# Router: the rows of token tile 3 are turned ahead of the first logits

### Which function is being tuned?

```python
m = rmsnorm(h, g_moe[i]).reshape(B * S, D)
ids, wts = hierarchical_route(m, w_router_g[i], b_router_g[i], w_router_e[i], b_router_e[i])
h = h + moe_dispatch(m, ids, wts, w_e_gate[i], w_e_up[i], w_e_down[i]).reshape(B, S, D)

def hierarchical_route(xf, w_rg, b_rg, w_re, b_re):
    g_logits = (xf @ w_rg).astype(jnp.float32)      # 8 groups
    g_prob = jax.nn.softmax(g_logits, axis=-1)
    ...
    e_logits = (xf @ w_re).astype(jnp.float32).reshape(N, N_GROUPS, EXPERTS_PER_GROUP)
    ...
    _, e_local = lax.top_k(e_prob + e_bias, TOPK)   # 2 of 8 experts
```

### What does the change do?

The call that turns tile 3 stands directly behind that of tile 2, ahead of the logits of tiles 0 and 1. Nothing else is changed; banks, waits and the other engines' programs are as before.

```diff
@@ -1977,9 +1977,9 @@
             turn_second(0)
             turn_second(1)
             turn_second(2)
+            turn_second(3)
             route(0)
             route(1)
-            turn_second(3)
             route(2)
             route(3)
```

### What did one profiled run look like?

One profiled execution on the slowest core, in us unless ns is written; L12 is line 12 of the kernel. 1 busy time (PEld: TensorE's weight loads), 2 busy tenths in 40 slices (PEclk: granted clock), 3 DMA queues, 4 the chain that ended last, 5 costly groups with the idle time before them and its releaser, 6 DMA issues.

```text
span 1198.4 us, 14824 instructions
## 1 busy us (share of the span) xinstructions
PE 1130.0 (94%) x5387; PEld 896.4 (75%) x5387; DVE 854.5 (71%) x978; ACT 760.8 (63%) x903; POOL 276.3 (23%) x175
## 2 busy tenths in 40 slices
PE   5999999999999999997599999999999999999997
PEld 4787778888888888886477777777777777777575
DVE  7589741333422624446899999999999999999774
ACT  6434752123322422225299999998999999999755
POOL 1021000000000401100135554443553344433100
PEclk9999999999999999996699999999999999999999
DMA  9102113322332143523689999999999999999521
GB/s 359 46 1 86 56 36 106 106 96 80 106 106 93 49 155 109 196 95 124 254 329 388 410 404 408 403 412 407 384 395 394 381 400 388 401 395 407 194 111 53
DMA packets 89271, 279.32 MB, mean 233 GB/s; under 512 B 16400, under 2 KB 50192, under 8 KB 63504
## 3 DMA queue, kind: packets, MB, share of 16 engines
q1 hardware_dynamic: 72480, 265.31, 57.0%
q0 software_dynamic: 9504, 8.42, 2.1%
q10 hardware_dynamic: 7248, 5.06, 1.4%
HBM read 283.46 MB, written 21.50 MB: 254 GB/s over the span
## 4 chain that ended last, share of the span: by engine, by line
PE 67%; DMA 17%; DVE 8%; ACT 4%; issue 3%; SPq 1%; POOLq 0%; DVEq 0%; ACTq 0%
DMA gu<-in_w_e_up_dram 14%; PE bank L1692 13%; PE bank L1690 13%; PE bank L1691 13%; PE bank L2019 5%; PE bank L2023 4%; DVE gu_lo L1534 4%; PE rows_bank L1690 3%; PE rows_bank L1691 3%; PE rows_bank L1692 3%; ACT gu_hi L946 2%; PE rows_bank L2011 2%; PE bank L1821 1%; PE rows_bank L1795 1%; PE bank L2031 1%
## 5 line engine op out<-in xcount | busy, mean ns | idle before, releaser
L1534 DVE TENSOR_TENSOR gu_lo<-gu,gu_hi 128x2048 fp32r<-128x2048 f32 x130 | 291.9, 2287 | 12.6 <-ACT gu_hi L946 11.7
L946 ACT ACTIVATE gu_hi<-gu 128x2048 fp32r<-128x2048 f32 x130 | 241.8, 1909 | 18.4 <-DMA gu<-in_w_e_up_dram 17.5
L1274 DVE TENSOR_TENSOR unit_lo<-unit_raw,unit_hi 128x2048 fp32r<-128x2048 f32 (+1 forms) x36 | 80.3, 2231 | 146.3 <-ACT unit_hi L837 146.3
L2019 PE MATMUL bank<-gu_hi,xs 128*128 128x512 f32 x520 | 138.2, 408 | 19.6 <-DVE xs L1547 19.0
L1540 DVE TENSOR_TENSOR dn_lo<-dn,dn_hi 128x2048 fp32r<-128x2048 f32 x65 | 148.3, 2281 | 1.1 <-ACT dn_hi L969 1.1
L837 ACT ACTIVATE unit_hi<-unit_raw 128x2048 fp32r<-128x2048 f32 (+1 forms) x36 | 65.5, 1821 | 127.7 <-PE bank L1692 106.9
L2023 PE MATMUL bank<-gu_lo,xs 128*128 128x512 f32 x520 | 129.1, 391 | 0.0
L2019 PEld LDWEIGHTS bank<-gu_hi,xs 128*128 128x128 f32 x520 | 93.8, 190 | 42.2 <-issue 20.3
L969 ACT ACTIVATE dn_hi<-dn 128x2048 fp32r<-128x2048 f32 x65 | 124.4, 1914 | 0.0
L621 POOL DMA_INDIRECT y_rows<-ysb,idx_y x33 | 56.7, 1719 | 260.6 <-ACT ysb L981 260.6
L2023 PEld LDWEIGHTS bank<-gu_lo,xs 128*128 128x128 f32 x520 | 97.8, 188 | 21.0
(11 more groups left out here) (430 smaller groups left out, 2285.3 us busy)
## 6 DMA issues: line engine op xcount, KB each, us to landing
gu<-in_w_e_gate_dram SPq DMA_DIRECT2D x65, 1024.0 KB, 9.4
gu<-in_w_e_up_dram SPq DMA_DIRECT2D x65, 1024.0 KB, 16.9
dn<-in_w_e_down_dram SPq DMA_DIRECT2D x65, 1024.0 KB, 12.5
unit_raw<-in_w_in_dram SPq DMA_DIRECT2D x20, 1024.0 KB, 5.0
unit_raw<-in_w_gproj_dram SPq DMA_DIRECT2D x8, 768.0 KB, 4.4
unit_raw<-in_w_mla_o_dram SPq DMA_DIRECT2D x4, 1024.0 KB, 4.6
unit_raw<-in_w_out_dram SPq DMA_DIRECT2D x4, 1024.0 KB, 4.8
wpg<-in_w_ple_gate_dram SPq DMA_DIRECT2D x4, 1024.0 KB, 16.1
```

The costliest lines, as they stand in the source:

```text
L946: act.activation(gu_hi[b][:, :, c].rearrange("p r k n -> p r (k n)"), gu[u][:, :, c].rearrange("p r k n -> p r (k n)"), ACT.Copy).then_inc ...
L1274: dve.tensor_tensor(unit_view(unit_lo[n % 2], n), unit_view(unit_raw[n % 3], n), unit_view(unit_hi[n % 2], n).bitcast(F32), ALU.subtract). ...
L1534: dve.tensor_tensor(*(m[:, :, c].rearrange("p r k n -> p r (k n)") for m in (gu_lo[u], gu[u])), gu_hi[u % 2][:, :, c].rearrange("p r k n - ...
L2019: pe.matmul(bank[GB[b]][:], xs2[b][:, k], gu_hi[b][:, :, k], start=(k == 0), stop=False)
```

### How fast was the old version?

| | before |
|---|---|
| median of 3 runs | 1201.46 us (1200.0 to 1202.4) |
| the profiled execution's own time | 1201.27 us |
| its span | 1198.4 us |
| TensorE matmul busy | 1130.0 us (94%) |
| VectorE busy | 854.5 us (71%) |
| ScalarE busy | 760.8 us (63%) |
| chain that ended last, TensorE's share | 67% |
| chain that ended last, DMA's share | 17% |

### What was predicted before the run?

The bound was taken to be TensorE's chain of turns and router logits, with the selection on VectorE waiting behind it. 1201.5 - 2.2 (1.6 turns, 0.6 early loads) - 0.8 (clock) = 1198.5 us, 8 in 10 between 1194.8 and 1200.8.

### Faster or slower?

About level: a run takes 0.46% less time than it did.

| | before | changed |
|---|---|---|
| median of 6 runs each | 1201.82 us (1200.0 to 1202.52) | 1195.82 us (1194.25 to 1197.6) |
| ratio | | 0.9954, 95% interval 0.9942 to 0.9965 |
| the profiled execution's own time | 1201.27 us | 1195.75 us |
| its span | 1198.4 us | 1194.0 us |
| mean granted clock of the profiled execution | 0.980 | 0.983 |

By the ratio the changed kernel is faster by 0.46%, 5.5 us; the two medians lie 6.0 us apart. In a later comparison, with 10 runs against 25 of the kernel before, the ratio was 0.9957 (0.9939 to 0.9975), 1193.55 against 1199.55 us.

The account below looks back on a forecast made before the run.

Parts of the forecast that it names:

- 1.6 us for the turns: TensorE ahead of the logits: tile 3's eight turns fit into the 1.02 us idle, bringing the selection forward by 1.6 us.
- 0.6 for ScalarE's early work: Row scaling and weight loads leave some 5 us sooner, winning 0.6 of VectorE's 0.85 us idle ahead of the first expert.
- 0.8 for the clock: TensorE during the logits: 0.8 us shaded for a later fall or none; a fall in about the old place held likelier.
- The gather's part: At the first expert: loads nearly through when the first gather starts, winning at most 0.85 us, counted as 0.6.
- the fall in the old place: TensorE during the logits: clock full at 548 to 550 us, half at 556 to 558, would fall about there again.
- the other branch: Filling the gap keeps TensorE's clock up: four tiles end near 555.2 instead of 561.1 us, 5.9 us sooner, 1195.6 us.
- The expert loop shifts as a whole: The expert loop behind the selection starts all its loads from its own progress, so it should shift as a whole.
- The strongest way to the other side: Clock falls before the first logits; tiles 0 and 1 cost about 2.5 us more than saved: 1202.5 us or above.

### Why was the prediction right in direction and too small?

The main cause of the measured 5.5 us is twofold. Times below are counted from the first turn of the router's rows on TensorE.

First, with TensorE's clock full (2.4 GHz) in both kernels, turning tile 3 early takes work off two chains. ScalarE no longer has tile 3's copies late, ahead of the row scaling and the selection's exponential, and TensorE has eight turns less between the first and the last logits. The first expert's matmuls then begin after 37.7 and 37.4 us (two profiles) instead of 42.0: 4.3 and 4.6 us sooner. Most of that is ScalarE's. In the kernel before with its idle stretch filled by turns that nobody reads, and ScalarE's scaling of tiles 0 to 2 taken ahead of tile 3's copies, they began after 38.4 us, 3.5 us sooner, though tile 3 was still turned late; the unread turns without the new order on ScalarE brought them to 41.6 us.

Second, the turn fills an idle stretch of 1.02 us on TensorE, behind which the clock fell to half (1.2 GHz) in one of two profiles of the kernel before, and, by the mean clocks, in about half of its executions. With the fall the first expert began after 44.0 us, 2.1 us later.

The forecast was 1198.5 us, 3.0 us below the 1201.5 us known then, with a range from 1194.8 to 1200.8 that held the measured 1195.82 us. That it held is in part luck, as its terms missed in both directions: 1.6 us for the turns (1.0 measured), 0.6 for ScalarE's early work (about 3.5), and 0.8 for the clock (2.1 in the executions with the fall, about 1.1 in the mean).

- **The eight turns of tile 3 fit into the idle stretch ahead of the logits and save 1.6 us.** They fit: the logits start after 3.85 us in the changed kernel and after 3.86 before. The 1.6 us was their cost at half clock. At full clock it is 1.0 us, shown by the kernel before with the stretch filled and ScalarE reordered, whose selection came 1.03 us behind the changed kernel's.
- **Early work on ScalarE helps only through earlier weight loads and the first gather, 0.6 us.** This step failed: a term was missing. With the clock full, the old order also leaves the selection waiting for ScalarE. Its exponential stands behind tile 3's copies, the last root, 4.25 us of row scaling and a table load, and VectorE sat idle for 2.24 us there. Taking the scaling ahead of tile 3's copies brought the selection forward by 1.74 us. In the profile of before that the prediction was made from, the logits ended at 561.4 us, later than ScalarE's work, and the wait could not be seen. The gather's part was right in kind and, against that profile, in size: from the selection's first matmul to the first expert's it took 16.1 us before and 15.6 and 15.3 us in the two profiles of the changed kernel, 0.5 and 0.8 us less. Against the full-clock profile of before (17.1 us) it was 1.5 and 1.8 us, as there the gather was issued while the DMA engines were still full with the experts' weights.
- **The clock falls in about the old place; filling the gap may keep it up, which would be 5.9 us.** This step failed: the fall in the old place was held likelier, and full clock through the logits was found in both profiles of the changed kernel. The last logits were taken up at 555.3 us, near the 555.2 us of the other branch, and the selection came 5.8 us sooner than in the profile with the fall. With 1.2 us of idle put back in the same place the clock fell again and the kernel took 1200.44 us, no faster than before (ratio 1.0015). With the eight turns doubled, no idle and still more narrow work, it stayed full and the kernel took 1195.67 us.
- **What the prediction took for granted: that the profile of before is typical.** It is one of two. In a second profile of the same kernel, with the same idle stretch, the clock stayed full through the logits. By the mean clock, 32 of 60 executions of before lay at the level of a fall (0.981 or less), against 1 of 16 of the changed kernel and 10 of 10 with the idle put back. The 5.8 us at the selection are gained in those executions alone; in the others it is 2.8 us (24.9 against 22.1 us).
- **The expert loop shifts as a whole.** Roughly. In the first profile of the changed kernel 5.1 of the 6.3 us gained at the first expert were left at the third, because the first expert ran 6.1 us at half clock (581.76 to 587.9 us) instead of 3.4 us before (588.32 to 591.7 us). In the second profile of the changed kernel the clock rose after 3.1 us, and the first expert was as quick as before: 6.0 us from its first matmul to its fold, against 6.2 before and 7.5 in the first. From the third expert to the last matmul the profiles of the two kernels differ by up to 2.3 us, which was not traced further.
- **The strongest way to the other side**, that turns weigh less than matmuls and the clock falls before the first logits, did not occur in any profile. Its price does not add up as written: 2.5 us more than the change saves would be 1204.0 us from 1201.5, not 1202.5.

The Trainium skill, page "TensorE: Matmul & The Clock Gate", section "What's actually happening", says that the monitor behind the clock runs free of the kernel, so that the same kernel meets the transition at different points. The two profiles of before agree: a fall at about 550.6 us in one, and in the other only after the logits were done. The same page, in "A second HAM failure mode: psum-queue depth-cycling", tells of frequent short idle stretches between groups of matmuls that make the clock oscillate. The case here is near that one and not the same: a single idle stretch of 1.23 us among the turns and logits came with a fall in its profile and with mean clocks of 0.981 or less in 10 of 10 executions.

Left open: how much of the 5.5 us each part makes in the mean. Taking the fall in half of the executions before, 2.1 us at the first expert gives 1.1, and with the 4.3 to 4.6 us at full clock 5.4 to 5.7 us; this is an estimate from four profiles. The mean clocks give about the same: executions of 0.984 or more were 4.5 us apart (1197.99 against 1193.48 us), and those of before at 0.981 or less took 2.0 us more. Where the clock rises late in the first expert, up to 1.4 us are lost again; how often that happens is not known. The fall's share of 32 in 60 rests on mean clocks, not on profiles, and 5 of 46 executions without the idle stretch lay as low.

### What carries over to other kernels?

A short wait of TensorE among narrow matmuls is worth filling with work that is due anyway, even where it looks like a microsecond: here the price could be the clock of the following 10 us. Before a sum is built on a stretch at half clock, look whether other executions of the same kernel have it, for instance by their mean clocks. When a stretch gets quicker, follow the other engines' chains to the same consumer, as the next one may be hidden just behind it; here it was ScalarE's, and it held both the selection and, through the stores and the loads behind them, the first gather.

### What did the runs show of the hardware that was not expected?

- The same program with the same idle stretch of 1.02 us had TensorE at half clock from about 550.6 us in one profile and at full clock to the end of its logits in another; with 1.23 us all ten executions had mean clocks of 0.981 or less.
- Narrow work without a gap kept the full clock: in the kernel with tile 3 turned twice, 40 turns of 128 columns and 64 matmuls of 144 and 72 columns ran from 544.99 to about 556.7 us without a fall.
- In its half-clock state the same kind of work, dense from 551 to 561 us in the profile of before, was not followed by a rise; the clock rose 3.4 us after the first expert's matmuls began (3.0 us in the second profile of before, 6.1 and 3.1 us in the two of the changed kernel).
- A row gather issued while the DMA engines were full with weight loads (share 1.00 until 582 us) let TensorE turn its rows 5.9 us after the issue; issued to idle DMA engines (share 0.00) it took 3.6 us.
